# Moving the norm statistics of two token halves inside a two-layer block, and a third buffer for the normed values

**Profile.** How to read it: one execution, slowest core, us unless ns; L and a number is a source line. 1 busy time by engine, 2 the same in 40 slices (tenths; PEclk the granted TensorE clock), 3 DMA queues, 4 the chain that set the end, 5 groups by cost and what they waited for, 6 DMA issues and landing times.

```text
span 1442.1 us, 16898 instructions
## 1 busy us (share of the span) xinstructions
PE 1373.7 (95%) x6720; PEld 1108.9 (77%) x6720; DVE 842.6 (58%) x1247; ACT 630.1 (44%) x1006; POOL 39.3 (3%) x34
## 2 busy tenths in 40 slices
PE   7999998879999999999999999999989999999995
PEld 5777765557888888888886777797878888888885
DVE  5576787458766767765846544356475553344335
ACT  5345556444445534322634544444444232333323
POOL 3000000003002200000000000000000000000000
PEclk9999999989999999999999999999999999999998
DMA  6423220232222223575031111223304432232321
GB/s 229 175 96 129 73 73 30 102 132 73 90 95 93 100 91 103 195 234 184 30 112 53 51 59 59 62 100 102 100 4 146 144 119 96 95 102 90 100 88 59
DMA packets 45611, 146.69 MB, mean 102 GB/s; under 512 B 4796, under 2 KB 11964, under 8 KB 45149
## 3 DMA queue, kind: packets, MB, share of 16 engines
q1 hardware_dynamic: 45388, 145.08, 30.0%
q10 hardware_dynamic: 144, 0.52, 0.1%
HBM read 142.18 MB, written 3.41 MB: 101 GB/s over the span
## 4 chain that ended last, share of the span: by engine, by line
PE 84%; DVE 8%; ACT 4%; DMA 2%; issue 2%; SPq 0%; DVEq 0%; ACTq 0%
PE PS L330 25%; PE PS L332 24%; PE PS L331 24%; DVE X L1614 1%; PE PS L993 1%; DVE wlo L296 1%; PE PS L984 1%; DVE mt L1608 1%; DVE G_b L1608 1%; PE PS L958 1%; PE PS L630 1%; PE PS L531 1%; PE PS L625 1%; PE PS L614 1%; DVE Hlo L1614 1%
## 5 line engine op out<-in xcount | busy, mean ns | idle before, releaser
L330 PE MATMUL PS<-Hhi,whi 128*128 128x512 f32 (+1 forms) x1104 | 433.0, 392 | 31.8 <-DVE wlo L296 11.6
L296 DVE TENSOR_TENSOR wlo<-raw,whi 128x1024 fp32r<-128x1024 f32 x206 | 252.7, 1233 | 359.5 <-ACT whi L285 359.3
L331 PE MATMUL PS<-Hlo,whi 128*128 128x512 f32 (+1 forms) x1104 | 422.7, 383 | 0.0
L332 PE MATMUL PS<-Hhi,wlo 128*128 128x512 f32 (+1 forms) x1104 | 422.3, 383 | 0.0
L285 ACT ACTIVATE whi<-raw 128x1024 fp32r<-128x1024 f32 x206 | 216.5, 1054 | 262.3 <-DMA raw<-in_w_down 116.3
L330 PEld LDWEIGHTS PS<-Hhi,whi 128*128 128x128 f32 x1104 | 211.9, 192 | 86.1 <-issue 21.9
L332 PEld LDWEIGHTS PS<-Hhi,wlo 128*128 128x128 f32 x1104 | 211.9, 192 | 40.2
L331 PEld LDWEIGHTS PS<-Hlo,whi 128*128 128x128 f32 x1104 | 212.1, 192 | 38.2 <-issue 1.0
L330 PE MATMUL PS<-Dhi,whi 128*128 128x512 f32 (+1 forms) x384 | 142.9, 372 | 0.0
L331 PE MATMUL PS<-Dlo,whi 128*128 128x512 f32 (+1 forms) x384 | 142.6, 371 | 0.0
L332 PE MATMUL PS<-Dhi,wlo 128*128 128x512 f32 (+1 forms) x384 | 142.6, 371 | 0.0
(11 more groups left out here) (382 smaller groups left out, 1818.2 us busy)
## 6 DMA issues: line engine op xcount, KB each, us to landing
raw<-in_w_up SPq DMA_DIRECT2D x88, 512.0 KB, 3.5
wm<-in_w_mod SPq DMA_DIRECT2D x48, 512.0 KB, 3.8
raw<-in_w_down SPq DMA_DIRECT2D x44, 512.0 KB, 3.5
raw<-in_w_g SPq DMA_DIRECT2D x16, 512.0 KB, 3.5
raw<-in_w_out SPq DMA_DIRECT2D x8, 512.0 KB, 3.4
raw<-in_w_o SPq DMA_DIRECT2D x8, 384.0 KB, 3.4
raw<-in_w_sq SPq DMA_DIRECT2D x4, 512.0 KB, 4.2
raw<-in_w_sk SPq DMA_DIRECT2D x4, 512.0 KB, 4.5
```

The costliest lines, as they stand in the source:

```text
L296: e.tensor_tensor(wlo[i % NS], raw[i % NS], whi[i % NS].bitcast(f32), ALU.subtract).then_inc(q["w_lo"], 1)
L330: e.matmul(o, lhs[0], rhs[0], start=first, stop=False, skip_group_check=own)
L331: e.matmul(o, lhs[0], rhs[1], start=False, stop=False, skip_group_check=own)
L332: return e.matmul(o, lhs[1], rhs[0], start=False, stop=last, skip_group_check=own)
```

**Old kernel.**

| what | value |
|---|---|
| time, median of 3 runs (lowest to highest) | 1442.99 us (1442.13 to 1443.58) |
| time of the profiled execution, its span | 1443.86 us, 1442.1 us |
| TensorE busy (matmul) | 1373.7 us, 95% of the span |
| VectorE busy | 842.6 us, 58% |
| ScalarE busy | 630.1 us, 44% |
| mean granted TensorE clock | 0.979 |
| chain that ended last | PE 84%, DVE 8%, ACT 4%, DMA 2%, issue 2% |

**Reference program.**

```python
def _rmsnorm(x, g):
    xf = x.astype(jnp.float32)
    y = xf * lax.rsqrt(jnp.mean(xf * xf, axis=-1, keepdims=True) + RMS_EPS)
    return (y * g.astype(jnp.float32)).astype(x.dtype)
...
    y = (jax.nn.gelu(gate, approximate=True) * val) @ w_down[l]
    x = x + _rmsnorm(y, ffn_post_norm[l])
# second block
    h = modulate(rmsnorm(x, g_pre1[l]), sh1, sc1)
...
    y = merge_branches(attn, fourier_mix(f), g_a, g_f, w_pa[l], w_pf[l], w_out[l])
    x = x + gt1 * rmsnorm(y, g_post1[l])
    h2 = modulate(rmsnorm(x, g_pre2[l]), sh2, sc2)
    x = x + gt2 * rmsnorm(conv_ffn(h2, w_up[l], conv_w[l], conv_b[l], w_down[l]), g_post2[l])
```

**Patch.**

- Feed-forward tails (`down`, both layers): the first block of half b is evicted by VectorE (`p_yb`), and ScalarE squares the evicted copy. TensorE sums half a's statistic after the second block of half b instead of the fourth, and ScalarE makes half a's rstd after the first block of half b instead of the fourth.
- Output projection of the second block: half a's statistic is summed in the middle of block 6 of half b instead of behind it; half b's rstd stands before the square of chunk 6 instead of chunk 7.
- `group_half_a`, layer 1: all eight sums of half b's squares run after block 5 of 0 to 7; before, two ran after block 5, two after block 6 and four after block 7. Layer 0 keeps its order.
- `normed`: the values go through three buffers instead of two, and VectorE makes the low part two chunks behind the value instead of one.

```diff
-    PY = {0: 0, 1: 8, 2: 24, 3: 34}
+    PY = {0: 0, 1: 8, 2: 23, 3: 33}
+    SQ = {0: 0, 1: 8, 2: 24, 3: 34}
+    n_v = [[G_a, G_b, sq_m[3]], [G_a, G_b, sq_m[14]]]
...
 # TensorE, down
-                    if h == "b" and i == 3:
-                        e.wait_ge(q["p_y"], PY[post] + 9)
+                    if h == "b" and i == 1:
+                        e.wait_ge(q["p_yb"], layer + 1)
                         post_stat(PA[post] + 7, 6, HALF["a"])
...
 # TensorE, group_half_a
-                if k in (5, 6):
+                if layer == 0 and k in (5, 6):
                     squares_sum(layer, "b", 2 * k - 10, sq)
                     squares_sum(layer, "b", 2 * k - 9, sq)
-            for c in range(4, 8):
-                squares_sum(layer, "b", c, sq)
+                if layer == 1 and k == 5:
+                    for c in range(8):
+                        squares_sum(layer, "b", c, sq)
+            if layer == 0:
+                for c in range(4, 8):
+                    squares_sum(layer, "b", c, sq)
...
 # TensorE, output projection
+                    if h == "b" and o == 6 and k == 3:
+                        e.wait_ge(q["p_y"], PY[2] + 2)
+                        post_stat(PA[2] + 7, 7, HALF["a"])
                 last.then_inc(q["out2_mm" if h == "a" else "w_done"], 1)
-                if h == "b" and o == 6:
-                    e.wait_ge(q["p_y"], PY[2] + 2)
-                    post_stat(PA[2] + 7, 7, HALF["a"])
...
 # ScalarE, down
+                    if h == "b" and i == 0:
+                        e.wait_ge(q["p_yb"], layer + 1)
+                        act(sq_p[0][:, HALF[h]], Y_A[:, o, HALF[h]], ACT.Square, "p_sq")
+                        post_rstd(f"p{post}a", 6, HALF["a"])
+                        continue
...
-                    if h == "b" and i == 3:
-                        post_rstd(f"p{post}a", 6, HALF["a"])
...
 # ScalarE, norm
-            act(Hhi[:, c, HALF[h]], G_abcd[c % 2][:, HALF[h]], ACT.Identity, "n_hi", bias=shift)
+            act(Hhi[:, c, HALF[h]], n_v[layer][c % 3][:, HALF[h]], ACT.Identity, "n_hi", bias=shift)
...
         for c in range(2, 8):
-            if c == 7:
+            if c == 6:
                 post_rstd("p2b", 7, HALF["b"])
...
 # VectorE, end of down (the two sums of down_sums_b and then the residuals follow)
+            o = DN_ORDER[0]
+            e.wait_ge(q["dn_o"], 15 * layer + 9)
+            ts(Y_A[:, o, HALF["b"]], PS[:, o, HALF["b"]], 1.0, 1.0, ALU.mult, ALU.mult, "p_yb")
...
 # VectorE, normed
-            for c in range(9):
+            for c in range(10):
                 if c < 8:
-                    if c >= 2:
-                        e.wait_ge(q["n_lo"], n + c - 1)
+                    if c >= 3:
+                        e.wait_ge(q["n_lo"], n + c - 2)
...
-                    stt(G_abcd[c % 2][:, cols], X[:, c, cols], gains[:, c:c + 1], G_r[:, cols], ALU.mult, ALU.mult, "n_v")
-                if c:
-                    e.wait_ge(q["n_hi"], n + c)
-                    stt(Hlo[:, c - 1, cols], G_abcd[(c - 1) % 2][:, cols], shift(c - 1), Hhi[:, c - 1, cols].bitcast(f32),
+                    stt(n_v[layer][c % 3][:, cols], X[:, c, cols], gains[:, c:c + 1], G_r[:, cols], ALU.mult, ALU.mult, "n_v")
+                if c > 1:
+                    e.wait_ge(q["n_hi"], n + c - 1)
+                    stt(Hlo[:, c - 2, cols], n_v[layer][(c - 2) % 3][:, cols], shift(c - 2), Hhi[:, c - 2, cols].bitcast(f32),
                         ALU.add, ALU.subtract, "n_lo")
```

More of the change, by code:

```diff
@@ L163, in build @@
     HClo = at("HClo", "M", 24576, [128, 8, 256], f32r)
-    sq_m = [at(f"sq_m{i}", "M", 2048 * i, [128, T]) for i in range(14)]
+    sq_m = [at(f"sq_m{i}", "M", 2048 * i, [128, T]) for i in range(15)]
+    n_v = [[G_a, G_b, sq_m[3]], [G_a, G_b, sq_m[14]]]
     sq_p = [G_s, G_b, G_a, G_c, G_d, sq_m[0], sq_m[1], sq_m[2]]
@@ L885, in tensor_program @@
         cK, cV = CH["w_k2"], CH["w_v2"]
-        e.wait_ge(q["p_y"], PY[1] + 16)
+        e.wait_ge(q["p_y"], PY[1] + 15)
         e.wait_ge(q["r_ln"], RS["p1a"])
@@ L1799, in post_sum @@
         def post_sum(layer, n, m, i, cols, sq=None):
-            e.wait_ge(q["p_sq"], PY[layer] + n + 1)
+            e.wait_ge(q["p_sq"], SQ[layer] + n + 1)
             if m > 1:
```

**Outcome.** About level: a run takes 0.34% less time than it did.

The changed kernel takes 1438.92 us (median of 6 runs, 1435.83 to 1442.25); the kernel before, run beside it as well, 1444.03 us (median of 6, 1442.13 to 1445.6). The ratio is 0.9966, with a 95% interval of 0.995 to 0.9981: 5.1 us less by the medians, 4.9 us by the ratio, between 2.7 and 7.2 us by its interval. The profiled execution spans 1436.7 us against 1442.1 us, 5.4 us less.

What follows compares the result with a forecast made beforehand. TensorE, busy 95% of the span, was taken as the bound, so only its waits for a norm could pay. The terms -1.4 - 2.6 - 1.4 + 0.5 + 0.1 gave -4.8 us: 1438.2 us, range 1436.2 to 1440.8.

Steps and rivals of the forecast that it cites:

- The main cause: Second layer, before half b's products: with all sums ahead of the last two blocks, TensorE's 2.60 us wait goes.
- The clock behind that gap: Second layer, half b's group: without the gap ahead of it, it gets back 1.4 us lost to a lowered clock.
- The earlier statistic in the output projection: Second layer, half a: the post-norm's statistic moves ahead of 12 products and the residual chain starts sooner; about 1.4 us gained.
- The first junction: First layer: rstd about 0.5 us earlier, but VectorE's two sums ahead of the residual wait for evictions; about 0.5 us later.
- The third buffers: Normed values: lagging the low part costs 0.14 us at the start; phases shortened only where TensorE is already slower than VectorE.
- The kernel's tail: End of the kernel: the same order of sums before the residual voids the early rstd; 0 to 0.1 us lost.
- The strongest way to the other side: First layer and tail: longer idle lowers the clock, second layer's gap only moves; about 1444 us, no separate chance given.

**Why the prediction was right in its size, and where it missed.**

Forecast were 1438.2 us (range 1436.2 to 1440.8), 4.8 us less than 1442.99 us, as a sum of five terms; measured were 1438.92 us against 1444.03 us, a ratio of 0.9966 (0.995 to 0.9981), 4.9 us less by the ratio. In what follows, half a and half b are the two halves of 256 tokens, worked on one after the other. The first junction (layer 0) is the norm between the first block and the second, and the second junction (layer 1) the one inside the second block. The high and the low part are the two fp32r parts of a normed value (Hhi and Hlo), of which TensorE needs both.

**The main cause.** The change gains because TensorE no longer stands still before half b's products in the second junction. Before, the last four sums of squares (1.89 us) came behind all of half a's products, and the chain from there (root, value, high part, low part) left TensorE idle for 2.60 us; now the chain runs behind two blocks of products that were there anyway. With only these sums moved the kernel took 1440.41 us against 1443.95 us, ratio 0.9973 (0.9963 to 0.9982), 3.9 us of 4.9 by the ratios; with everything but these sums moved it took 1442.48 us, 1.6 us less than before. The stage in the trace is 2.73 us shorter where 2.60 us were forecast.

**The clock behind that gap: right mechanism, size taken too surely.** Forecast was that half b's group of products would get back 1.4 us of a clock lowered by the gap. That was read off half a's group (10.19 us against 8.73 us at full clock); half b's own first 10.16 us had the same mean of 0.83. In the trace it took 11.62 us at full clock instead of 13.10 us at 0.87, 1.48 us less. That the idle time is the reason is shown by dummy matmuls in the two gaps: the ways to the products became hardly shorter (0.15 us in one, nothing in the other), and the kernel became 2.7 us faster (1441.11 us, 0.9973 to 0.999), both groups at full clock. But the forecast took the drop for certain. In the traces of the seven kernels that have such gaps there are twelve of 2.6 to 2.9 us at these two places. Nine were followed by the lower clock and three by full clock, with the same work around them; of the five before half b, three were followed by the lower clock. The term is worth 1.48 us in an execution that had the drop and nothing in one that had not, 0.9 us on average by the count of half b and 1.1 us by that of both. The profile of before that the forecast rested on had the drop at both places, so that the forecast term and the two traces agree to 0.1 us is in part luck.

**The earlier statistic in the output projection: right.** Forecast were 1.4 us; the way to half a's first product became 1.47 us shorter, and with this part alone 1.65 us. The difference is near what the longer way to the first low part costs: from the first value on VectorE to the first product 1.93 us (1050.36 to 1052.29), before 1.80 us (1051.38 to 1053.18). As forecast, the gap of 2.8 us before half a and the lower clock behind it stayed in the change's trace.

**The first junction: right in sign, but by another term.** Forecast was 0.5 us later, since two sums ahead of the residual must wait for ScalarE; it was 0.26 us, and with the feed-forward tails changed alone 0.04 us. The residual does start 0.39 us later, but nearly nothing of that reaches TensorE: VectorE's first normed value comes 18.53 us behind the tail's first eviction, before 18.51 us. What the forecast did not see is that VectorE, in the kernel before, stood 0.46 us between two of its later sums, and that this stop is gone in each trace with the changed tails and there in each without. The profile names VectorE's own sum as what ended it; why it vanishes is open. Most of the 0.26 us comes from the third buffers, for which the forecast had no term here. With them the low part is made a chunk later, and that costs 0.13 us before half a (from the first value to the first product 1.72 us, before 1.59 us) and 0.11 us before half b (from the first of the last sums to the first 512-column product 16.22 us, before 16.11 us; with the tails alone 16.11 us). So the sign was luck: the term that was forecast measured 0.04 us at most.

**The third buffers: a cost, and no gain seen.** Forecast was 0.14 us lost in the second junction and nothing elsewhere. It was 0.13 us there and 0.24 us in the first junction. No stage between the landmarks became shorter by them: the first junction's group over half a takes 8.73 us and the second's over half b 11.62 us at full clock, with and without them.

**The kernel's tail: wrong in sign, small.** Forecast was 0 to 0.1 us lost; 0.3 us were gained. The order was read rightly: with the tails changed alone the root is made 1.46 us earlier, but in VectorE's program two sums of half b's squares stand ahead of the residual, and ScalarE makes those squares only after the root. The step that failed is the timing of these two sums: they let 0.26 us through, where the forecast had none left. From the tail's first eviction to the end it takes 26.98 to 27.03 us in the three traces with the changed tails and 27.23 to 27.32 us in the five without. The tails alone measured 1.0001 (0.999 to 1.0012), which cannot tell 0.3 us from nothing. The Trainium skill, page "TensorE: Matmul & The Clock Gate", section "Architectural detail: the array is 16× 32×32, not 1× 128×128", calls the queues of ScalarE and VectorE strict FIFO; the trace agrees: with the tails alone the residual started at 1424.89 us, behind a sum that had waited 2.08 us, though its root was started at 1423.24 us and took 0.42 us.

**The strongest way to the other side** (longer idle time in the first junction and in the tail lowers the clock there too, 1444 us) did not happen: TensorE's idle time before half a's statistic grew from 1.09 to 2.47 us, but the granted clock stayed at 1.00 from 690 to 710 us in all three traces with the changed tails, and that stage is 0.26 us longer in all.

**What is open.** The parts run alone add up to more than the whole: 3.9 and 2.5 us against 4.9. The 0.4 us that the third buffers cost is a part of that. The intervals (2.6 to 5.3, 1.2 to 3.8, 2.7 to 7.2) allow the rest, and so do drops of the clock that come in some executions only. Such drops are there: the stretch from the first junction's first 512-column product to the eviction of half a's block 6 in the output projection is touched by no edit, and it took 298.07 us in one trace, 299.55 to 299.67 us in three and 301.15 to 301.39 us in four. Near its beginning stand 3.6 us of one-column matmuls, from 742.2 us on in the kernel before. The windows of TensorE around them (stretch, length, PE busy, PEclk, DMA share, GB/s) show a drop in the kernel before, and none in the kernel with only the sums moved, which comes second here:

```profile
740.00:750.00 10.00, 10.00 (x53) 0.83 0.42 164
```

```profile
740.00:750.00 10.00, 10.00 (x60) 1.00 0.46 177
```

So 1.6 us of the difference between these two traces have nothing to do with the edit. Over the 34 executions of the kernel before the picture is the same: the ten with a mean clock of 0.977 or 0.978 span 1442.2 to 1444.3 us, the three with 0.981 or 0.982 span 1437.7 to 1440.1 us. That the 6.4 us of the parts against the 4.9 us of the whole come of this is still not shown. The third buffers were not run by themselves.

**What to carry to other kernels.**

A norm between two products costs the engine of the products only what stands behind its last input: put the sums that close a statistic ahead of products that are ready, as many as the chain behind the sum is long (here 2.5 us of chain behind 2.7 us of products), and look in the program order of every other engine for what stands ahead of the first consumer, since an earlier root was worth 0.3 us of its 1.46 here. When a gap of TensorE is priced, add the clock behind it, but as a chance and not as a sum: this kernel lost 1.5 us behind most gaps and nothing behind others, and one profile shows only one draw. Before two traces are compared stage by stage, compare a long stretch that the edit leaves alone: here it differed by up to 3.3 us.

**What the runs showed of the hardware that was not expected.**

Whether a short gap lowers TensorE's clock is not settled by its length or by the work around it. In steady work with a gap after every second weight chunk, sixteen of them of 1.7 to 1.9 us, seven of eighteen were followed by a stretch at 1.2 GHz, each costing 1.6 to 1.7 us (12.6 against 11.0 us for the same 48 matmuls), and eleven by none. The two longest, 2.84 and 2.06 us, were among the eleven. Even the gaps of 2.6 to 2.9 us in the second junction escaped three times in twelve, and one of 2.5 us in the first junction in each of three traces. The Trainium skill, page "TensorE: Matmul & The Clock Gate", section "What's actually happening", says that the window in which TensorE's activity is judged is "free-running — it doesn't reset when your kernel starts"; by that, equal gaps would meet it at different phases, and seven of eighteen fits with it, though no run here set the phase and watched the result.

The seven are also not scattered at random: they stand behind gaps 1, 3, 6, 8, 11, 13 and 15, never two in a row, and of all ways to choose seven of eighteen only one in forty does that. Phases could make such an order, with gaps that come 13.0 us apart behind full clock and 14.6 us behind a drop. A drop that spares the next gap would make it too; in the second junction both gaps, 19 us apart, had their drop in two traces. No run separates the two.

Cheap dummy work can be worth its place: eleven small fp32 matmuls that nothing reads, in each of two gaps, made the kernel 2.7 us faster, since they stood where TensorE had nothing else to do.
